# Gate vectors made as columns and spread through DRAM, and the last tile of a down projection finished in the next up projection

## The diff under test

The gate's two weight tiles now go through `ada_cols`, which gives the gate as eight columns; two small VectorE steps add the bias and scale them, a store writes them to a DRAM scratch `gd`, and some steps later `ada_spread` reads them back into all partitions. The bias rows, the spread activation and the row of ones are gone. In the first down projection the last tile's root, normalisation and store are no longer done at its end: they are put into the plan of side work of up projection 1, at its steps 3 and 5, with the whole tile normalised and stored at once; the second down projection ends as before.

```diff
...
-    arow = [sb(OFF_BC + i * 2048, [1, 512], F32, "arow") for i in range(4)]
-    r_arow = [newres("arow%d" % i, OFF_BC + i * 2048, 2048) for i in range(4)]
-
-    def ada_gate(nt, gb, rgb):
-        half = nt % 2
-        wt, wr = side[nt]
-        i_ = {4: 0, 5: 1, 10: 2, 11: 3}[nt]
+    gcol = [sb(OFF_TQ + 2304 + i * 32, [128, 8], F32, "gcol") for i in range(2)]
+    r_gcol = [newres("gcol%d" % i, OFF_TQ + 2304 + i * 32, 32) for i in range(2)]
+    r_gd = [Res("gd0"), Res("gd1")]
+
+    def ada_gate(i_):
+        nts = ((4, 5), (10, 11))[i_]
         bi = brot.next()
-        g = PEGroup(pe, bank_res[bi])
-        g.mm(bank_ap[bi], ones_f[0:1, 0:128], arow[i_], [r_arow[i_], r_const])
-        for kc in range(KC):
-            g.mm(bank_ap[bi], cactb[:, kc, :], wt[:, kc, :], [r_cactb, wr], last=(kc == KC - 1))
-        dve.op(lambda e: e.tensor_scalar(gb[:, half * 512:(half + 1) * 512], bank_ap[bi], 1.0, 1.0 / ALPHA, ALU.add, ALU.mult),
-               reads=[bank_res[bi]], writes=[rgb])
+        ada_cols(nts, bi)
+        dve.op(lambda e: e.scalar_tensor_tensor(gcol[i_], bank_ap[bi][:, 0:8], 1.0, pvec[:, PV_BGT + 8 * i_:PV_BGT + 8 * i_ + 8], ALU.add, ALU.add),
+               reads=[bank_res[bi], r_pvec], writes=[r_gcol[i_]])
+        dve.op(lambda e: e.tensor_scalar(gcol[i_], gcol[i_], 1.0 / ALPHA, None, ALU.mult), reads=[r_gcol[i_]], writes=[r_gcol[i_]])
+        with nc.allow_non_contiguous_dma(reason="a column of 1024 numbers"):
+            sp.dma(gd[i_].rearrange("(k p) -> p k", p=128), gcol[i_], own("gds%d" % i_), reads=[r_gcol[i_]], writes=[r_gd[i_]])
+
+    def ada_spread(i_):
+        gb, rgb = ((g1b, r_g1), (g2b, r_g2))[i_]
+        sp.dma(gb, gd[i_:i_ + 1, :].broadcast_to([128, D]), own("gdl%d" % i_), reads=[r_gd[i_]], writes=[rgb])
...
-    def down(b, fT, r_fT):
+    def down(b, fT, r_fT, last):
         offs = [OFF_H[0] + i * 4096 for i in range(4)] + [OFF_CB + 16384 + i * 4096 for i in range(4)]
         x1 = [sb(o_, [128, D], F32, "x1r") for o_ in offs]
         r_x1 = [newres("x1r%d" % t, o_, 4096) for t, o_ in enumerate(offs)]
                 e2(t - 1)
                 e3(t - 1)
             resid(1, t)
-            e1(t)
+            if last or t < NT - 1:
+                e1(t)
         for q_ in range(3):
             ws_release(tl[q_][2])
-        e2(NT - 1, True)
+        if last:
+            e2(NT - 1, True)
+        else:
+            plan.add(3, e1, NT - 1)
+            plan.add(5, e2, NT - 1)
+            plan.add(5, e3, NT - 1)
...
         elif n == 4:
             modulate(2)
         elif n == 18:
-            for nt in (4, 5):
-                ada_gate(nt, g1b, r_g1)
+            ada_gate(0)
             for nt in (6, 7):
                 ada_load(nt, OFF_H[1] + (nt % 2) * 8192, "h%d" % (nt % 2))
+        elif n == 21:
+            ada_spread(0)
 
     def xc0_side(n):
         if n in (8, 19):
             for i in range(4):
                 side["ring"][1](i)
         if n == 11:
-            for nt in (10, 11):
-                ada_gate(nt, g2b, r_g2)
+            ada_gate(1)
+        if n == 14:
+            ada_spread(1)
...
-    down(0, fT, r_fT)
-    fT, r_fT = up(1, H2[1]["h2T"], H2[1]["r_h2T"], no_side)
-    down(1, fT, r_fT)
+    down(0, fT, r_fT, False)
+    fT, r_fT = up(1, H2[1]["h2T"], H2[1]["r_h2T"], plan.run)
+    plan.done()
+    down(1, fT, r_fT, True)
...
```

More of the change, by code:

```diff
@@ L33 @@
 EPS = 1e-5
-PV_BIN, PV_BAO, PV_BUP, PV_CBW, PV_C, PV_MASK, PV_CAB, PV_LAG, PV_LAB, PV_BADA = 0, 56, 64, 96, 120, 128, 132, 196, 260, 324
-NPV = 356
+PV_BIN, PV_BAO, PV_BUP, PV_CBW, PV_C, PV_MASK, PV_CAB, PV_LAG, PV_LAB, PV_BADA, PV_BGT = 0, 56, 64, 96, 120, 128, 132, 196, 260, 324, 356
+NPV = 372
 class Res:
@@ L263, in build_program @@
     cst_d = din("cst", [128, 256])
-    rows_d = din("rows", [1, 2048])
     bc_d = din("bc", [128, 6144])
@@ L274, in build_program @@
     x1d = nc.dram_tensor("x1d", [TPC, D], F32, kind="Internal").ap()
+    gd = nc.dram_tensor("gd", [2, D], F32, kind="Internal").ap()
     NWB = 4
@@ L311, in build_program @@
     o = 0
-    pvec = sb(o, [128, NPV], F32, "pvec"); o += 1440
+    pvec = sb(o, [128, NPV], F32, "pvec"); o += 1504
     OFF_TAB = o
@@ L317, in build_program @@
     ident = sb(o, [128, 128], BF16, "ident"); o += 256
-    ones_f = sb(o, [1, 128], F32, "onesf"); o += 512
     dg3 = [sb(o + i * 768, [128, 3, 128], BF16, "dg3") for i in range(2)]; o += 1536
@@ L327, in build_program @@
     cact = sb(o, [128, 8], BF16, "cact"); o += 64
-    OFF_CACT = o
-    cactb = sb(o, [128, 8, 128], BF16, "cactb"); o += 2048
+    OFF_CACT = o; o += 2048
     assert o <= C_SZ, o
@@ L334, in build_program @@
     r_wtab = newres("wtab", OFF_TAB, NG * LAGS * R * 2)
-    r_cactb = newres("cactb", OFF_CACT, 2048)
     r_dg3 = [Res("dg3a"), Res("dg3b")]
@@ L709, in build_program @@
         P1["load"](i)
-    for i in range(4):
-        sp.dma(arow[i], rows_d[0:1, i * 512:(i + 1) * 512], own("arow%d" % i), writes=[r_arow[i]])
     sp.dma(cst_f, cst_d, own("cst"), writes=[r_cstf])
@@ L714, in build_program @@
     dve.op(lambda e: e.memset(eps2_t, EPS / (ALPHA * ALPHA)), writes=[r_const])
-    dve.op(lambda e: e.memset(ones_f, 1.0), writes=[r_const])
     dve.op(lambda e: e.tensor_copy(ident, identf), reads=[r_identf], writes=[r_ident])
@@ L726, in build_program @@
             P1["trans"](i - 2)
-    dve.op(lambda e: e.tensor_copy(cactb, cact.unsqueeze(2).broadcast_to([128, 8, 128])), reads=[r_cact], writes=[r_cactb])
     dve.op(lambda e: e.tensor_copy(cmask, cst_f), reads=[r_cstf], writes=[r_cmask])
@@ L1337 @@
     ba = f(b_ada).reshape(6, D)
-    for i, sec in enumerate((0, 1, 3, 4)):
+    for i, sec in enumerate((0, 1, 3, 4, 2, 5)):
         pv[:, PV_BADA + 8 * i:PV_BADA + 8 * i + 8] = pp(ba[sec])
@@ L1344 @@
     pv[:, PV_C:PV_C + 8] = pp(c)
-    rows = np.concatenate([ba[2], ba[5]])[None, :]
     bcv = np.concatenate([f(v_).reshape(-1) for v_ in (ln1_g, ln1_b, ln2_g, ln2_b, b_o, b_down)])
@@ L1360 @@
         pvk[:, PV_MASK + 1] = 1.0
-        m = dict(xs=xsk, pvec=pvk, rows=rows, bc=bcm, wtab=wtab, cst=cst)
+        m = dict(xs=xsk, pvec=pvk, bc=bcm, wtab=wtab, cst=cst)
         m.update(wts)
```

## The program it belongs to

```python
mod = c_act @ w_ada + b_ada                          # c_act = silu(c), one vector of 1024
shift1, scale1, gate1, shift2, scale2, gate2 = split(mod, 6)
h = layernorm(x) * (1 + scale1) + shift1
merged = ...                                         # two gated branches on h @ w_in
out = merged @ w_o + b_o
x = layernorm(ALPHA * x + (1 + gate1) * out, ln1_g, ln1_b)
h = layernorm(x) * (1 + scale2) + shift2
f = square(relu(h @ w_up + b_up))                    # 1024 -> 4096
out = f @ w_down + b_down                            # 4096 -> 1024
x = layernorm(ALPHA * x + (1 + gate2) * out, ln2_g, ln2_b)
```

## The kernel as it stood

| | before |
|---|---|
| time, median of 3 | 1190.25 us |
| profiled execution: time / span of its slowest core | 1189.46 / 1188.4 us |
| TensorE (PE) busy | 1115.2 us, 94% |
| VectorE (DVE) busy | 674.2 us, 57% |
| ScalarE (ACT) busy | 426.9 us, 36% |
| GpSimd (POOL) busy | 162.6 us, 14% |
| spans of the eight cores | 1185.0 to 1188.4 us |
| mean granted TensorE clock of a core | 0.992 to 0.995 |

### One profiled run, no edit

The page is one execution under the profiler, slowest core; times in us unless marked ns, Lnnn a source line. Parts: engine busy times, 40 slices in busy tenths (PEclk is TensorE's granted clock), DMA queues, the critical chain, the costliest instruction groups (busy, mean ns, idle before and its releaser), DMA issues.

```text
span 1188.4 us, 19065 instructions; the slowest of 8 cores (1185.0 to 1188.4 us)
## 1 busy us (share of the span) xinstructions
PE 1115.2 (94%) x6512; PEld 580.6 (49%) x6512; DVE 674.2 (57%) x1131; ACT 426.9 (36%) x754; POOL 162.6 (14%) x141
## 2 busy tenths in 40 slices
PE   1399999999999999999999999999999989999994
PEld 1265776444445677644444444444444434444441
DVE  6243766946653266588788767776045832210567
ACT  3231335834442233583466644556000034420000
POOL 4000011112100000111321021210150000003300
PEclk9999999999999999999999999999999989999998
DMA  9999776998646753398764694637955499554412
GB/s 214 151 170 174 112 104 88 178 183 160 72 72 92 109 88 46 50 176 156 125 121 97 125 155 108 124 72 172 183 78 99 94 209 169 84 83 72 71 54 88
DMA packets 151782, 141.93 MB, mean 119 GB/s; under 512 B 37860, under 2 KB 140516, under 8 KB 151432
## 3 DMA queue, kind: packets, MB, share of 16 engines
q0 software_dynamic: 104144, 86.65, 52.8%
q1 hardware_dynamic: 47544, 54.07, 16.6%
HBM read 202.04 MB, written 16.78 MB: 184 GB/s over the span
## 4 chain that ended last, share of the span: by engine, by line
PE 77%; DVE 11%; issue 5%; DMA 5%; ACT 1%; DVEq 0%; POOL 0%; another core or an unknown queue 0%; ACTq 0%; SPq 0%; POOLq 0%
PE bank L161 77%; DMA wada<-w_ada 4%; DVE slot L484 2%; DVE x1r L499 2%; DVE x1r L1122 1%; DVE gt L1120 1%; DMA y<-x1r 1%; DVE wo L1247 1%; DVE fT L1102 1%; PE bank L515 1%; DVE x L499 1%; DVE x L501 1%; DVE x L648 0%; DVEq L72 0%; ACT slot L489 0%
## 5 line engine op out<-in xcount | busy, mean ns | idle before, releaser
L161 PE MATMUL bank<-hT,wb 128*128 128x512 bf16 (+4 forms) x2304 | 414.7, 333 | 6.5 <-DVE hT L743 3.3
L161 PEld LDWEIGHTS bank<-hT,wb 128*128 128x128 bf16 x2304 | 222.2, 97 | 174.5 <-issue 15.2
L161 PE MATMUL bank<-h2T,wb 128*128 128x512 bf16 x1024 | 226.4, 381 | 6.6 <-ACT rr L1100 4.9
L161 PE MATMUL bank<-wb,fT 128*128 128x512 bf16 x1024 | 221.3, 379 | 1.0 <-ACT rr L1100 1.0
L161 PEld LDWEIGHTS bank<-h2T,wb 128*128 128x128 bf16 x1024 | 100.1, 98 | 127.7 <-issue 10.8
L161 PEld LDWEIGHTS bank<-wb,fT 128*128 128x128 bf16 x1024 | 100.2, 98 | 122.0 <-issue 1.5
L1102 DVE TENSOR_TENSOR fT<-rr 128x512 bf16<-128x512 bf16 x128 | 63.9, 514 | 98.9 <-ACT rr L1100 98.8
L1100 ACT ACTIVATE rr<-bank,pvec 128x512 bf16<-128x512 f32 x128 | 84.2, 683 | 97.4 <-PE bank L161 86.0
L489 ACT ACTIVATE slot<-slot,eps 128x1 f32<-128x1 f32 (+1 forms) x65 | 17.9, 291 | 275.4 <-DVE slot L486 257.4
L802 ACT ACTIVATE sg<-bank,pvec 128x396 f32<-128x396 f32 (+3 forms) x96 | 51.8, 541 | 93.1 <-PE bank L161 81.2
L1120 DVE TENSOR_TENSOR gt<-bank,g2b 128x512 f32<-128x512 f32 x32 | 21.7, 680 | 107.8 <-PE bank L161 107.8
(11 more groups left out here) (102 smaller groups left out, 1051.0 us busy)
## 6 DMA issues: line engine op xcount, KB each, us to landing
wb<-w_in POOLq DMA_DIRECT2D x18, 1024.0 KB, 14.4
wb<-w_up POOLq DMA_DIRECT2D x16, 1024.0 KB, 12.0
wb<-w_down POOLq DMA_DIRECT2D x16, 1024.0 KB, 9.8
wada<-w_ada POOLq DMA_DIRECT2D x12, 1024.0 KB, 21.2
wb<-w_in POOLq DMA_DIRECT2D x20, 512.0 KB, 11.3
xt<-xs SPq DMA_DIRECT2D x16, 512.0 KB, 12.4
x<-xs SPq DMA_DIRECT2D x16, 512.0 KB, 5.7
x1d<-x SPq DMA_DIRECT2D x16, 512.0 KB, 3.7
```

Of the source, the lines that this page charges most:

```text
L161: inst = pe.h.matmul(out, lhsT, rhs, start=self.first, stop=last)
```

## Measured

New time over old: 1.003, so close to no change.

| | before | after |
|---|---|---|
| time, median of all 12 runs | 1190.36 us | 1194.33 us |
| ratio, 95% interval | | 1.003 (1.0019 to 1.004) |
| profiled execution: time / span of its slowest core | 1189.46 / 1188.4 us | 1194.86 / 1193.8 us |
| spans of the eight cores | 1185.0 to 1188.4 us | 1174.1 to 1193.8 us |

Before, all cores ended within 3.4 us of each other. After, two cores ended at 1174.1 and 1175.4 us, and the last at 1193.8 us. Which core is last after the change differs from run to run.

A forecast was written before the change was run, and what follows sets the result against it. TensorE was taken to set the time where the change acts. 1190.25 less 7.9 (gates) and 6.5 (down to up) gave 1175.9 us; allowing for small waits, likeliest 1176.4 us, range 1172.5 to 1180.5.

The forecast's parts named there:

- 7.9 us less for the gates: Two gates on TensorE: each was to fall from 5.67 us to 1.74 us, as 64 matmuls giving columns; 7.9 us in all.
- 6.5 us less for TensorE's wait for emptied PSUM banks: End of first down projection: deferring the last tile removes 4.94 us idle and about 2.2 us low clock; 6.5 us counted.
- the store, the read back and the small VectorE steps are off the path: New gate steps: claimed to cost no time, as gates are first read several steps later, by bias products and scaled output weights.
- The way to a slower kernel that the prediction named: Gate's 1,024 four-byte pieces hold the queue; weights behind GpSimd come late, TensorE waits some 8 us per gate; slower: chance 0.02.
- I see nothing else that holds TensorE: Down to up projection: with the last tile deferred, ScalarE empties banks early and nothing else delays TensorE; behind the 6.5 us.

## Looking back

### Why the prediction was wrong

The forecast was 1176.4 us, by 7.9 us less for the gates and 6.5 us less for TensorE's wait for emptied PSUM banks at the start of the second up projection, with the new store and read back held to be off the path. The kernel became slower, by a ratio of 1.003 (1.0019 to 1.004), to 1194.33 us.

**The main cause.** Each gate is written to DRAM as 1,024 pieces of 4 bytes, and while these land the other transfers around them stall. On the slowest core TensorE then stood 10.2 us for the normalised conv output and ran on at half its clock for about 5 us more. With nothing changed but the layout of that store, 128 runs of 32 bytes instead of 1,024 pieces of 4 (the gate's entries then stand in another order), the kernel took 1184.76 us (ratio to before 0.9955, 0.9937 to 0.9972) and the longest such wait was 2.8 us. With the 1,024 pieces kept but sent to another place of SBUF, and the gates' values left out, it took 1182 to 1187 us, with 1.7 us. So it is the small writes into DRAM, and not the number of packets alone. That TensorE comes to this point earlier is the smaller part, the 2.8 us and less that stayed.

**The total of the sum came out on a core that did not wait, its terms did not.** Stretches read from TensorE's timelines, in us:

```
stretch                        before, core 7   after, core 6   after, core 3
start to first gate                 104.5           104.7           103.6
first to second gate                131.8           127.8           129.9
second gate to up projection 1      705.7           703.9           717.0
up projection 1                     118.8           110.5           116.1
down projection 1 to the end        127.6           127.2           127.3
span                               1188.4          1174.1          1193.8
```

Core 6 is 14.3 us shorter, where the two terms make 14.4, but that nearness is luck. The stretches of the gates gave 4.0 and 1.8 us, 5.8 instead of 7.9; 1.5 us of the difference went in up projection 0, which took 146.1 us instead of 144.6 us on every core, and the cause of that was not looked for. Up projection 1 gave 8.3 instead of 6.5. And the shortest core after stands beside the longest before: core 6 itself went from 1185.9 to 1174.1 us, 11.8 us. On core 3 the stretch behind the second gate is 13.1 us longer than on core 6, 10.2 us of waiting and 2.4 us of low clock, and up projection 1 is 5.6 us longer. The time is that of the slowest of eight cores, and a sum from the trace of one core says nothing of how the cores spread.

**The step that failed first** is "the store, the read back and the small VectorE steps are off the path". I looked for who reads the gates, and they are read late. I did not look at what else was in the DMA queues at that moment. In the kernel before, the DMA engines are busy throughout the 30 us before that point, and on its slowest core the last conv transfer, issued at 252.4 us, lands 6.0 us later at 258.4 us; the group that reads it starts at 260.1 us and comes to it with its seventh matmul, 1.3 us on, so that it had 3 us to spare. After the change that transfer took 14.9 us. A store does not have to be waited for to cost; it is enough that the transfers beside it are late by more than that. The way to a slower kernel that the prediction named, four-byte pieces that hold up the transfers, at about 1192 us, was the right kind of harm, with a chance of 0.02 that was far too small. It had another victim in mind, the weights behind GpSimd; they too took 19.5 us, instead of 6.5 to 10.9 on the cores before, but it was the conv output that TensorE ran out of.

**The second step that failed** is "I see nothing else that holds TensorE" for the up projection. With the last tile of the first down projection finished later, and the gates made as before, the kernel took 1188.96 us (ratio 0.9993, 0.9983 to 1.0003): no change. The bank wait was down to at most 1.0 us on all cores, seven of them ended at 1179.9 to 1184.6 us, and one at 1189.3 us. What held that one was a weight tile. Three weight tiles are issued when the first down projection ends; the third is needed some 41 us later, at three steps of 13.8 us. In the kernel before it landed 26.4 to 35.8 us after its issue, by core; with the tile deferred it landed after 36.0 us on one core and 43.2 us on the slowest, 3.3 us too late, and the low clock behind the wait made that 6 us. The reason is a side effect of the deferral: the last tile's store is done earlier, so the 4 MB of residual loads of the next down projection start earlier, 12.9 us behind the issue of that weight tile instead of 18.0 to 19.4 us, and run beside those weights. With the loads held back, and the 32-byte stores, the late third tile was gone on every core and the time was 1182.07 us (ratio 0.9936, 0.9916 to 0.9955).

**What is left of the distance to 1176.4 us**, some 6 us, goes with waits of up to 3.9 us for the conv output and up to 2.3 us for the first of the three weight tiles; that is read from the trace of that run and not isolated further.

**What stays open.** How the small writes make other transfers stand is not shown. Whether a core is held up by its own or by those of its neighbours was not tested: no run had only one core storing. The packet records of the traces point to the neighbour in the pairs 0 and 1, 2 and 3, 4 and 5, 6 and 7. In the changed kernel cores 3, 4 and 7 begin at 252.0 to 252.2 us to have packets of 256 bytes within SBUF that took 3.4 to 4.9 us at the longest, where they mostly take 18 to 31 ns, before a tenth of their own 4-byte pieces had been sent; cores 2, 5 and 6 had issued their stores two to four microseconds earlier and sent nine tenths of the pieces by 250.7 to 251.4 us. In the run with the new gates alone such packets begin on core 0 at 249.6 us, and its own store was issued only at 252.98 us; core 1 had sent its pieces from 247 to 250 us. Times count from each core's own first instruction. Nor is it known why the first store cost little in the profile of the changed kernel (2 us between the two gates on its slowest core) and much in the run where only the second was widened, though the kernel is the same up to there (up to 5.0 us of waiting for the shuffled conv input, 1192.35 us in all, not told apart from the changed kernel). With the new gates alone three cores waited 0.5 to 2.8 us at this place, so it differs between runs.

### What to carry to other kernels

A transfer that nobody waits for still has a price where the DMA engines are full: look at what stands in the queues beside it and how many microseconds those have to spare, and do not write a vector to DRAM in 4-byte pieces where a layout with longer runs will do. Before a wait is taken out, ask what will start earlier with it and what that runs beside: on eight cores that load the same weights, 5 us less on TensorE are worth only what the slowest core's next transfer allows. And read the spans of all cores first: if they spread after a change where they stood together before (here from 3.4 to 19.7 us), look for waits that differ from core to core.

### What the runs showed of the hardware

- 4 KB in 4-byte pieces took 16.0 us and 34.1 us to land in DRAM on the slowest core, 3.7 us and 10.0 us in 32-byte runs (second and first store, core 3 in both), and 5.2 us and 18.1 us as 4-byte pieces within SBUF. On core 6, with little else in its queues, the last 4-byte packet of the second store went out at 251.3 us and the store landed at 257.7 us, 6.4 us later; with 32-byte runs and within SBUF the last packet came 0.5 to 0.6 us before the landing. The Trainium skill, "DMA: Bandwidth & Descriptors", under "Specifications", says that below 512 bytes a transfer is done as read-modify-write, and under "Why small descriptors are slow (HBM only)" that transfers within SBUF do not pay for small pieces. The runs agree on where it hurts; whether one core's small store makes another's transfers stand is in neither section, and here only suggested by the order in time.
- In four of the six profiles with the deferred tile, the changed kernel's among them, the wait for up-projection weights fell on the two cores of each pair unequally: with the deferral alone cores 0 to 7 waited 1.7, 0, 0, 3.3, 2.3, 0, 0 and 4.0 us, with the small stores in SBUF 3.7, 0.3, 3.2, 0, 2.5, 0.7, 0 and 4.7 us, so in each of the pairs 0 and 1, 2 and 3, 4 and 5, 6 and 7 one core was served, or nearly so, and the other waited. With only the second gate's store widened, or with the loads held back, both cores of two pairs waited. The Trainium skill, "HBM Reference", opening line and "Specifications (TRN2)", has pairs of cores share a memory stack and its bandwidth; these four profiles fit that, and no run here tests it.
- Waits of TensorE of 3.3 and 4.7 us for a weight tile each came with about 3 us more, lost at a granted clock of 0.55 to 0.76 in the windows around them; in the 5 us before them it was 1.00.
